# A streaming-encoder block on eight cores: S5 of the own tokens in blocks of eight, and convolution products in column tiles

### What is the reference?

```
h = rmsnorm(x); z = h @ w_in          # columns: S5 512 | value 512 | gate 512
y_ssm  = s5_mixer(z[..., :512]);  y_conv = conformer_conv(value, gate)
x = x + concat([y_ssm, y_conv]) @ w_out
x = x + peer_ffn(rmsnorm(x));     return rmsnorm(x)

# s5_mixer, 32 groups of 16 channels, 64 complex states each
lb = exp(lam*dt);  s[t] = lb * s[t-1] + bb @ u[t]
y = Re(c @ s) + d_skip*u;  y = gelu(y);  y = y * sigmoid(y @ glu_w + glu_b)
# conformer_conv: h = value * sigmoid(gate); causal depthwise conv over 31 tokens; LayerNorm; silu
# peer_ffn: queries, top 16 of 128x128 keys in each of 8 heads; gather u_tab and v_tab rows of the 16 experts
```

### What was edited?

S5 of the own tokens takes the form that the past has. The window's 64 sub-blocks go through `sub_inputs` (64 products 64x64) and `sub_states` together, own ones too. One table of powers with 31 exponents (8 backward, 8 forward, 8 of sub-blocks and 7 of eight sub-blocks) serves all, made on DVE in 128x496 operations and two sines and one exponential on ACT; POOL's tables go. Within a block of eight tokens the output is a convolution with eight matrices: `own_kernels` (32 products of `c_eff` with `ab`) forms them, ACT masks them, DVE transposes them in 32x32 squares (`kd`), ACT copies them on the diagonal of `kernels`, which POOL has zeroed, and `own_block` applies them to `uT`. The state at the head of each block is found by a scan over eight blocks (`block_states`, 128 columns), spread to the eight tokens (`own_states`) and multiplied by `c_eff` (`state_outputs`).

The convolution products split in two: the own 64 tokens in two column tiles of 64x256 and the 32 tokens ahead of them in four of 32x128; one sum of squares for each follows the u-products' fourth and fifth chunk, and the mean squares the sixth. POOL makes one tap product where it made two; DVE makes the other itself. SP's order and its waits change as the diff shows.

```diff
+REV, FWD, NEAR, FAR = slice(0, SUB), slice(SUB, 2 * SUB), slice(2 * SUB, 2 * SUB + RUN), slice(
+    2 * SUB + RUN, 2 * SUB + RUN + RUNS)
+NK = 2 * SUB + RUN + RUNS
...
+            sp.dma_start(xc, xc_d).then_inc(xc_in, 16)
             sp.dma_start(c_in, cblk_d).then_inc(cb_in, 16)
-            sp.dma_start(xc, xc_d).then_inc(xc_in, 16)
             sp.dma_start(winc[:, 0], winc_d[:, 0]).then_inc(winc_in[0], 16)
...
 
+            sp.wait_ge(sq_added, 2)
+            sp.dma_start(wout[:, 0:CT, :], wout_d[:, 0:CT, :]).then_inc(wout_in[0], 16)
             sp.wait_ge(u_done, 4)
...
-            sp.wait_ge(y_done, 1)
+            sp.wait_ge(z_done, 2)
             for i in range(2):
                 half = slice(i * CT, (i + 1) * CT)
...
+            sp.wait_ge(g_done, 1)
+            sp.dma_start(wdiag, wdiag_d).then_inc(wdiag_in, 16)
+            sp.wait_ge(v_done, 1)
+            sp.dma_start(wq[1], wq_d[1]).then_inc(wq_in[1], 16)
+            sp.wait_ge(ht_done, 1)
+            sp.dma_start(wout[:, CT:NC, :], wout_d[:, CT:NC, :]).then_inc(wout_in[1], 16)
             sp.wait_ge(cv_done, 1)
-            for hp in range(1, HP):
+            for hp in range(2, HP):
...
-            for half in range(2):
-                pool.wait_ge(scan_done, half + 1)
-                turn_back(tt, step, half).then_inc(own_done, 1)
-
-            pool.wait_ge(hc_done, 1)
-            for a in (3, 2):
-                tt(cprod[a - 1], *taps_of(a), ALU.mult).then_inc(cprod_done, 1)
-
+            tt = pool.tensor_tensor
+            pool.memset(kernel_flat, 0.0).then_inc(kernels_zero, 1)
+
+            pool.wait_ge(hc_done, 2)
+            pool.wait_ge(cprod_dve, 1)
+            tt(cprod[2], *taps_of(3), ALU.mult).then_inc(cprod_done, 1)
...
+            for q in range(QUADS):
+                rows = slice(q * PW, (q + 1) * PW)
+                act.activation(kernels[rows, :, rows], kd[rows], ACT.Copy).then_inc(kernels_out, 1)
+
...
+                    own_square_sums()
+                if k == SUMS_AT[2]:
+                    mean_squares()
+            for n in range(4):
+                input_table(n)
+            for j in range(4):
+                u_product(NC - 2, j)
+                u_product(NC - 1, j).then_inc(u_done, 1)
+                if j in TABLES_AFTER:
+                    for n in TABLES_AFTER[j]:
+                        input_table(n)
...
+                for g in range(b * SUB, (b + 1) * SUB):
+                    for j2 in range(2):
+                        rows = slice(j2 * 64, (j2 + 1) * 64)
+                        mm = pe.matmul(PS[rows, b, (g % SUB) * NSUB:(g % SUB + 1) * NSUB],
+                                       u_sb[rows, g].rearrange("p j h -> p (j h)"), ident[rows, rows], start=True,
+                                       stop=True)
+                mm.then_inc(ut_done, 1)
...
+                for a in range(PAIRS):
+                    for ri, ab in enumerate((ab_r, ab_i)):
+                        mm = pe.matmul(PS[a % 4 * PW:(a % 4 + 1) * PW, 5, (a // 4) * P:(a // 4 + 1) * P],
+                                       c_eff[:, ri, a, :], ab[:, a].rearrange("p j h -> p (j h)"), start=(ri == 0),
+                                       stop=(ri == 1), skip_group_check=True)
+                mm.then_inc(kt_done, 1)
...
+                for k in range(NC):
+                    for e in range(2):
+                        mm = pe.matmul(bank[e * OWN:(e + 1) * OWN, 0:H_OWN], xc[:, k, HALO:XC],
+                                       winc[:, half, k, e * H_OWN:(e + 1) * H_OWN], **flags[k])
+                for k in range(NC):
+                    for q in range(4):
+                        mm = pe.matmul(bank[q * HALO:(q + 1) * HALO, H_OWN:H_ALL], xc[:, k, 0:HALO],
+                                       winc[:, half, k, q * P:(q + 1) * P], **flags[k])
+                mm.then_inc((g_done, v_done)[half], 1)
...
+                for lag in range(SUB):
+                    for a in range(CT):
+                        pe.matmul(PS[:, 6, a * OWN:(a + 1) * OWN].rearrange("p (c j) -> p c j", j=SUB)[:, :, lag:SUB],
+                                  kernels[:, a * SUB + SUB - 1 - lag, :],
+                                  uT[:, a, :].rearrange("p (c j) -> p c j", j=SUB)[:, :, 0:SUB - lag], start=False,
+                                  stop=False, skip_group_check=True)
...
+            for b in range(4):
+                sub_inputs(b)
+            sub_states(0)
+            sub_states(1)
+            own_kernels()
             own_inputs()
-            pe.wait_ge(uto_out, 2)
...
-            own_outputs(0)
-            sub_states(1)
-
-            pe.wait_ge(h_done, 1)
-            pe.wait_ge(us_out, 16)
-            for a in range(CT):
-                mm = pe.transpose(PS[:, 7, a * XC:(a + 1) * XC], h_sb[:, a * P:(a + 1) * P], ident[0:XC, 0:XC])
-            mm.then_inc(ht_done, 1)
+            conv_product(0)
+            conv_product(1)
+            own_block()
+
...
-                dve.tensor_tensor_scan(flat_r_r, factors, flat_d_r, 0.0, ALU.mult, ALU.add)
-                dve.tensor_tensor_scan(flat_r_i, factors, flat_d_i, 0.0, ALU.mult, ALU.add).then_inc(scan_done, 1)
...
+                c_n, s_n = (x[:, :, NEAR] for x in (cos, sin))
+                banked = lambda x: x.rearrange("p (b a) k -> p b a k", b=2)[:, :, :, later]
+                z_r, z_i = (PS[:, ri:4:2, :].rearrange("p b (a c) -> p b a c", a=HALF)[:, :, :, PAST:NSUB - 1]
+                            for ri in range(2))
+                tt(banked(d_r), z_r, banked(c_n), ALU.mult)
+                tt(banked(q_0), z_i, banked(s_n), ALU.mult)
+                tt(banked(d_i), z_i, banked(c_n), ALU.mult)
+                tt(banked(q_1), z_r, banked(s_n), ALU.mult).then_inc(z_read, 1)
...
+                dve.tensor_tensor_scan(flat(w_r), flat(decay), flat(d_r), 0.0, ALU.mult, ALU.add)
+                step(dve.tensor_tensor_scan(flat(w_i), flat(decay), flat(d_i), 0.0, ALU.mult, ALU.add))
+                tt(d_r, w_r, c_n, ALU.mult)
+                tt(q_0, w_i, s_n, ALU.mult)
+                tt(d_i, w_r, s_n, ALU.mult)
+                step(tt(q_1, w_i, c_n, ALU.mult))
+                tt(d_r, d_r, q_0, ALU.subtract)
+                step(tt(d_i, d_i, q_1, ALU.add))
...
+                            for x in (d_r, d_i))
+                a_r, a_i, n_i = (x.rearrange("p a (o j) -> p a o j", o=1).broadcast_to([P, HALF, OWN_SUB, SUB])
+                                 for x in (pr[:, mine, FWD], pi[:, mine, FWD], neg_pi[:, mine]))
+                for i, (s, power) in enumerate(((s_r, a_r), (s_i, n_i), (s_r, a_i), (s_i, a_r))):
+                    ins = tt(own_s[i][:, mine].rearrange("p a (c j) -> p a c j", j=SUB), s, power, ALU.mult)
+                ins.then_inc(e_done, 1)
...
+            past_state(0)
+            dve.wait_ge(kt_out, 2)
+            dve.transpose(kd.rearrange("p n m -> p (n m)"), masked).then_inc(kd_done, 1)
+            past_state(1)
+            dve.wait_ge(uto_out, 2)
+            tt(u_skip, uT, vec[:, V_D:V_D + CT].rearrange("p (a o) -> p a o", o=1).broadcast_to([P, CT, OWN]), ALU.mult
+               ).then_inc(skip_done, 1)
+            block_states()
+            own_states(0)
+            own_states(1)
+
...
+            dve.wait_ge(hc_done, 2)
+            step(tt(cprod[1], *taps_of(2), ALU.mult))
+            dve.sem_inc(cprod_dve, 1)
+            step(dve.tensor_reduce(cv[:, 2, :], cprod[1], AX_X, ALU.add))
             dve.wait_ge(cprod_act, 1)
```

636 lines of the change are left out of this document (275 added, 361 removed).

### What did one profiled run look like?

The page is one execution under the profiler, slowest core; times in us unless marked ns, Lnnn a source line. Parts: engine busy times, 40 slices in busy tenths (PEclk is TensorE's granted clock), DMA queues, the critical chain, the costliest instruction groups (busy, mean ns, idle before and its releaser), DMA issues.

```text
span 368.6 us, 3150 instructions; the slowest of 8 cores (361.2 to 368.6 us)
## 1 busy us (share of the span) xinstructions
PE 233.2 (63%) x1044; PEld 89.8 (24%) x1044; DVE 217.8 (59%) x499; ACT 79.5 (22%) x176; POOL 184.5 (50%) x191
## 2 busy tenths in 40 slices
PE   2999989872887767500654564665646657655683
PEld 1434436652863334300210000000000000000110
DVE  2683499999991175405899442985447845444302
ACT  3825722461844211002200010100011000000101
POOL 3023800793700008752387773688863888887100
PEclk9999789896969996955695555556555555555588
DMA  7995606000999976998899999999999999999961
GB/s 201 253 289 206 233 0 220 2 2 0 283 300 313 317 242 178 307 312 289 227 285 286 308 329 321 310 362 332 330 302 327 317 310 325 326 325 309 326 246 32
DMA packets 23823, 93.83 MB, mean 255 GB/s; under 512 B 2688, under 2 KB 2944, under 8 KB 22528
## 3 DMA queue, kind: packets, MB, share of 16 engines
q0 software_dynamic: 18432, 67.12, 56.9%
q1 hardware_dynamic: 5296, 26.39, 23.2%
q10 hardware_dynamic: 80, 0.13, 0.1%
HBM read 93.36 MB, written 0.26 MB: 254 GB/s over the span
## 4 chain that ended last, share of the span: by engine, by line
DVE 27%; DMA 27%; POOL 11%; PE 11%; another core or an unknown queue 8%; issue 7%; ACT 4%; SPq 4%; DVEq 0%; POOLq 0%; ACTq 0%
DMA reg_c<-v_tab_in,eid 15%; DMA reg_c<-u_tab_in,eid 7%; POOL reg_c L456 6%; POOL reg_c L449 5%; DMA reg_b<-xc_in 4%; PE PS L837 3%; DVE reg_b L1121 2%; PE PS L797 2%; DVE reg_c L1172 2%; PE PS L878 2%; DVE topi L1124 2%; SPq L338 2%; SPq L334 2%; DVE reg_c L1035 1%
## 5 line engine op out<-in xcount | busy, mean ns | idle before, releaser
L878 PE MATMUL PS<-reg_c,reg_b 128*64 128x512 f32 x256 | 111.5, 972 | 71.5 <-DMA reg_c<-v_tab_in,eid 41.3
L1172 DVE SCALAR_TENSOR_TENSOR reg_c<-reg_c,xn 128x1024 f32<-128x1024 f32 x64 | 77.3, 1234 | 52.8 <-DMA reg_c<-u_tab_in,eid 40.8
L449 POOL DMA_INDIRECT reg_c<-u_tab_in,eid x64 | 65.0, 1016 | 83.1 <-DVE eid L1142 58.5
L456 POOL DMA_INDIRECT reg_c<-v_tab_in,eid x64 | 76.9, 1201 | 21.1 <-issue 14.6
L878 PEld LDWEIGHTS PS<-reg_c,reg_b 128*64 128x64 f32 x256 | 18.4, 190 | 163.9 <-issue 85.5
L626 PE MATMUL PS<-reg_a 128*128 128x512 f32 x64 | 30.4, 632 | 7.1 <-ACT reg_a L469 7.1
L589 ACT ACTIVATE gact<-dots 128x4 f32<-128x4 f32 x16 | 3.3, 205 | 131.4 <-issue 70.2
L688 PE MATMUL PS<-reg_a,reg_b 128*96 128x512 f32 x32 | 18.4, 701 | 0.5 <-ACT reg_c L511 0.5
L626 PEld LDWEIGHTS PS<-reg_a 128*128 128x128 f32 x64 | 12.7, 203 | 24.0 <-issue 16.9
L847 PE MATMUL PS<-ident,q_sb 128*128 128x128 f32 x8 | 2.3, 374 | 19.9 <-ACT q_sb L573 19.9
L1187 DVE SCALAR_TENSOR_TENSOR gates<-gates,gstat,gact 128x4 f32<-128x4 f32 x16 | 3.5, 221 | 18.4 <-ACT gact L589 16.9
(11 more groups left out here) (260 smaller groups left out, 356.0 us busy)
## 6 DMA issues: line engine op xcount, KB each, us to landing
reg_a<-wq_in SPq DMA_DIRECT2D x3, 2048.0 KB, 17.8
reg_a<-winc_in SPq DMA_DIRECT2D x2, 2048.0 KB, 13.1
reg_b<-wout_in SPq DMA_DIRECT2D x2, 2048.0 KB, 12.4
reg_a<-xw_in SPq DMA_DIRECT2D x8, 256.0 KB, 6.4
reg_a<-winu_in SPq DMA_DIRECT2D x8, 256.0 KB, 8.5
reg_c<-wq_in SPq DMA_DIRECT2D x2, 1024.0 KB, 9.5
reg_a<-wdiag_in SPq DMA_DIRECT2D x1, 1984.0 KB, 9.4
reg_c<-u_tab_in,eid POOLq DMA_INDIRECT x64
```

The costliest lines, as they stand in the source:

```text
L449: pool.indirect_dma_start(uring[:, s, :], None, u_tab, bass.IndirectOffsetOnAxis(ap=eid[:, hp, k:k + 1], axis=0)).then_inc(u_full[s], 16)
L456: pool.indirect_dma_start(vring[:, s, :], None, v_tab, bass.IndirectOffsetOnAxis(ap=eid[:, hp, k:k + 1], axis=0)).then_inc(v_full[s], 16)
L878: mm = pe.matmul(PS[h * OWN:(h + 1) * OWN, 4, :], v_lhs[:, b % LHS_SLOTS, n % BATCH, :], vring[:, s, h * BANK:(h + 1) * BANK], start=(n == ...
L1172: ins = stt(uring[:, s, :], uring[:, s, :], 1.0, xn[:], ALU.mult, ALU.mult, accum_out=dots[:, hp, k:k + 1])
```

### How long did it take before?

| | before |
|---|---|
| median of 3 runs | 368.45 us (368.33 to 369.26) |
| profiled execution | 370.77 us |
| its span on the slowest core (3) | 368.6 us, mean granted clock 0.710 |
| the other cores' spans | 361.2 to 365.3 us |
| busy in the span: PE, DVE, POOL | 233.2, 217.8, 184.5 us |
| busy in the span: ACT | 79.5 us |
| moved by DMA | 93.83 MB, mean 255 GB/s |

### Faster or slower?

Run time went down by 2.7%.

| | before | after |
|---|---|---|
| median of the runs on one chip | 368.86 us (368.33 to 371.37, 4 runs) | 359.06 us (358.81 to 360.40, 4 runs) |
| ratio, 95% interval | | 0.973 (0.968 to 0.978) |
| profiled execution, span of core 3 | 370.77, 368.6 us | 358.81, 357.0 us |
| first gather on core 3 | 138.41 us | 129.15 us |

The kernel is 9.8 us faster; 13.9 were forecast. 359.06 lies in the range (349 to 363.5) and above the forecast's own 351.5 to 357.5.

The account below looks back on a forecast made before the run. Until the first gather the chain ran mostly on DVE, with a PE and ACT tail, then full DMA engines. PE's summed steps put the first mean 13.9 us earlier: 368.45 - 13.9 = 354.5 us, range 349 to 363.5.

Parts of the forecast that it names:

- The path moves from DVE to PE: Convolution and S5 part: the end moves from DVE to PE; DVE's `h` at 78.5, 3 us before PE needs it.
- u complete at 46.7: PE up to u: square sums, mean squares and table transposes come ahead, so u is complete at 46.7 us.
- Inputs 4.7: PE's 64 sub-block input products of 64x64: 0.074 us each, 4.7 us in all.
- The first rival: Small products dearer: array halves take turns on one PSUM bank, inputs cost 4.7 us more, 359 us; chance 0.17.
- The rule weighed above: Transposes don't count as busy for PE's clock; the 32 table transposes would then cost 2.7 to 4.8 us more.
- States 4.7, to 56.7: PE's 64 sub-block state products of 64x64, after the inputs: 4.7 us, ending at 56.7 us.
- "hidden": SP's transfers: second `winc` half requested at 46.7, needed at 68; 2 MB need 6.4 us, so no cost.
- In-block products "7.3" and state outputs "2.8 to 4.4": PE: 32 in-block products at 0.227 each, 7.3 us; then 64 state outputs behind `hc`, 2.8 to 4.4 us.
- the second rival: Clock falls for a fifth of 43 us of new PE work: 5 to 9 us more, about 361; chance 0.09.
- The first mean at 98.3: First LayerNorm mean on PE, after taps and projections: at 98.3 us instead of 112.16, 13.9 us earlier.
- From the first mean to the first gather, "one to one": Tail on PE and ACT: the 13.9 us gain carries through, first gather at about 124.5 instead of 138.41 us.
- The gathers keep their length: Expert gathers from first gather to end: unchanged, some 230 us as before.

Follow-up runs that it names:

- e3: Changed kernel with the second `winc` half requested after the first half of the states instead of when u is done; 361.55 us, 0.975 of the kernel before.
- e4: Changed kernel with the gate's convolution products between the two halves of the states, own inputs in PSUM bank 6; 363.70 us, 0.986 of the kernel before.
- e1: Changed kernel with every `own_block` product over all 64 columns, output not the reference's; 357.26 us, 0.967 of the kernel before.
- e5: Changed kernel with four clock-holding products in the pause before the last projections; 360.95 us, 0.979 of the kernel before.
- e8: Changed kernel with the second query table requested after the convolution instead of after the value product; 359.49 us, 0.977 of the kernel before.

### Why was the prediction right, and where it was not?

*The path moves from DVE to PE, and the first gather with it.* Right. `h` was ready at 79.35, PE had its transposes at 82.9, 3.5 us behind (3 were forecast); DVE's own steps came within 0.7 us: past state 6.0 for 6.2, stream transpose 1.25 for 1.2, block states 3.5 for 4.2, own states 4.91 for 5.0.

*u complete at 46.7.* 46.13. *Inputs 4.7.* 3.95: the two row halves of the array on one PSUM bank cost 0.062 a product, less than the states with 0.065. The first rival fell. The Trainium skill's rule (TensorEngine Tiling (Array Packing), Gotcha 1: PSUM Pressure), that different row tiles cannot use one bank at a time, shows no cost here; the measurement decides.

*The clock through the transposes.* In 35 to 46 us the 32 table transposes run and the granted clock is 1.00. The rule weighed above from the Trainium skill, TensorE: Matmul & The Clock Gate, Part 4, by which these could have let it fall, does not show on core 3. It is not excluded: on one core of one run (e3, core 5) the clock was 0.50 from 37.5 to 40.9 us. And the row that the prediction set against the rule is weaker than it took it for. Of the 2.06 us of work in 76 to 80 only 1.04 were transposes; this is their row before:

```profile
76.36 1.04 PE L682 MATMUL PS<-ident,reg_a 128*128 128x128 f32 x8
```

*States 4.7, to 56.7.* 58.75: the pause of 2.85 was not in the sum or among the rivals, and the clock fell behind it (2.98 for the second half, 1.97 on other cores). This was given back by the convolution products, 11.1 for 12.8, so these ended at 74.1, forecast 74.0: two errors that met. The step that missed the pause is "hidden", said of the second `winc` load: nobody waits for its data, but a piece of PE's program comes later beside it (e3, e4).

*In-block products "7.3" and state outputs "2.8 to 4.4" at the full clock.* This step failed by its size. 8.42 and 5.88 on core 3; e1 shows that the same products cost 7.25 and 4.43 where the clock stays. 0.227 was right for each, the clock was not. It was the second rival, given 0.09, with its price of 5 to 9 us; the price was 2.6, on core 3 with the states 3.6. I had looked for idle spells as its condition; PE was busy 4.00 of 4.00 in 80 to 84 us and got 0.55. The sign named for it, 0.9 or more between 47 and 92 us, came out at 0.89 on core 3. That narrower operands could bring the products down to 4 us, the lower end of the forecast's own range, was wrong: with the clock at 1.00 they took 7.21.

*The first mean at 98.3.* 101.11. The state outputs, the taps behind them (to 96.0) and the gate are in one row on PE, so the lower clock comes through whole: from the start of `own_block` to the first mean it is 26.5 us on core 3 and 23.5 in e1, where the forecast has 24.0 (74.35 to 98.3). So this is the same miss once more. (The forecast's own terms make the channels ready at 97.4, not 97.7.)

*From the first mean to the first gather, "one to one".* It was 26.25 us before and 28.04 after: the last projections 5.35 instead of 3.65 (e5). The same pause, 2.16 us before and 2.25 after, ended at the full clock before and at the lower level after; I had taken the tail over unchanged. The row before:

```profile
118.32 3.65 PE L797 MATMUL PS<-reg_b,yc 128*64 128x512 f32 x16 [2.16 <-ACT yc L561]
```

*The gathers keep their length.* Core 3 took 227.9 for 230.2, the median core 222.8 for 226.6. Forecast with no change; a gain of 2 to 4 us in its place, which is luck. e8 excludes the second query table; the cause stays open.

In the profiled execution: 4.65 us later than forecast at the gather, 2.3 back in the gathers, which makes 359.2 for 356.9; it took 358.81. The rest to the median is that the profiled run before was 2 us above its median and the one after was not, so taking 2.3 off was too much.

### What carries over to other kernels?

When work moves to an engine with a variable clock, sum it at both levels; that the engine is busy throughout is no proof of the upper one (2.6 us here in `own_block` and the state outputs, 1.65 behind a pause). Count a long row of small products as program to be fetched as well: the pause stood at a place in the program and grew beside a large transfer, and the times of the instruction queue's packets show it. A result that matches in the sum can hide terms that miss both ways; compare term by term.
